# Attention blocks at a stride of five route tiles, P V in pairs, and keys and values of the next stage split around P_A

### What is the reference?

```python
h = x @ w_in[l] + b_in[l]      # q | k | v | gate_A | u | v_B | gate_B | route_A | route_B
y_a = swa_sinks(q, k, v, sinks[l]) * silu(g_a)     # window 128, 8 query heads, 2 kv heads of 64
y_b = chunked_sgu(gelu(u_b), gelu(v_b), ...) * silu(g_b)
merged = sigmoid(r_a) * (y_a @ p_a[l]) + sigmoid(r_b) * (y_b @ p_b[l])
out = merged @ w_out[l] + b_out[l]
x = layernorm(ALPHA * x + out, ln_g[l], ln_b[l])
```

### Which lines change?

From stage 4 on, a block of attention starts every five route tiles instead of every four, so the last block's third and fourth scores and its norm stand in P_B (behind tiles 1, 3 and 5). P V of blocks 0 and 1 stands behind route tile 14, that of blocks 2 and 3 behind the fourth q tile of the next stage, with the odd block's bank taken from the scores' pool. Keys of the next stage move ahead of P_A, values stay behind it, and the two share one weight slab that is loaded ahead of P_A's. P_B may use seven banks instead of five. Two of the four x gains of ScalarE move from P_B to route tiles 8 and 13. In the first four stages the stride stays four. The copies that carry the last block's keys and values to the next stage are issued by GpSimd ahead of P_A, and keys wait for their own copy alone.

```diff
-            seq += [(s + 1, S_Q)] * later + [(s, S_PA)] + [(s + 1, S_KV)] * later + [(s, S_WO), (s, S_WO + 1)]
+            seq += [(s + 1, S_Q), (s + 1, S_KV)] * later + [(s, S_PA), (s, S_WO), (s, S_WO + 1)]
...
     def attn_at(s, i):
-        o = 0 if s < EARLY else 1
-        pv = [j for j in range(4) if 4 * j + 8 + o == i]
-        turn = [j for j in range(4) if 4 * j + 6 + o == i]
-        norm = [j for j in range(4) if 4 * j + 3 == i]
-        sc = [(j, c) for j in range(4) for c in range(4) if 4 * j - 1 + c == i]
+        if s < EARLY:
+            pv = [j for j in range(4) if 4 * j + 8 == i]
+            turn = [j for j in range(4) if 4 * j + 6 == i]
+        else:
+            pv = {14: [0, 1], 23: [2, 3]}.get(i, [])
+            turn = [j for j in range(4) if 5 * j + 7 == i]
+        n = 4 if s < EARLY else 5
+        norm = [j for j in range(4) if n * j + 3 == i]
+        sc = [(j, c) for j in range(4) for c in range(4) if n * j - 1 + c == i]
...
-    def last_pv(s):
-        return "q", 0 if s < EARLY else 1
...
     def turn_at(s, here):
-            at = (("pb", 0), ("pb", 2), ("pb", 4), ("pb", 6))
+            at = (("pb", 0) if s < EARLY else ("r", 8), ("pb", 2) if s < EARLY else ("r", 13), ("pb", 4), ("pb", 6))
...
     # TensorE
         def q_part(s):
             for c in range(4):
                 features(s, S_Q, c, ("q", s, c), q_mm, q_ev(s, c), pool=wide(s, "Q2"))
                 if s > 0:
                     extra(s - 1, ("q", c))
+                    attn(s - 1, 20 + c)
...
         def pv(s, j):
-            b, freed = banks.take("O", ("pv", s, j), pvx_ev(s, j))
+            odd = s >= EARLY and j % 2 == 1
+            b, freed = banks.take("S2" if odd else "O", ("pv", s, j), pvx_ev(s, j))
...
         def merge(s, k, m):
-            b, freed = banks.take("W" if k == S_PB else wide(s), (k, s, m), out(s, m))
+            b, freed = banks.take(wide(s, "Q2" if k == S_PB else "W2"), (k, s, m), out(s, m))
...
             if s + 1 < NS:
                 q_part(s + 1)
+                k_part(s + 1)
             else:
-                pv(s, 3)
+                for c in range(4):
+                    attn(s, 20 + c)
             for m in range(8):
                 merge(s, S_PA, m)
             if s + 1 < NS:
-                kv_part(s + 1)
+                v_part(s + 1)
...
     # ScalarE
             for m in range(8):
+                if m % 2:
+                    attn(s, 16 + m // 2)
                 extra(s, ("pb", m))
             if s + 1 < NS:
                 q_part(s + 1)
+                k_part(s + 1)
             for m in range(8):
                 extra(s, ("pa", m))
-            ahead = 3 if s < EARLY else 5
-            for i in range(ahead):
-                seed_out(s, i)
-            if s + 1 < NS:
-                kv_part(s + 1)
-            for i in range(ahead, 8):
+            for i in range(8):
                 seed_out(s, i)
...
     # VectorE
-            if s + 1 < NS:
-                for c in range(4):
+            for c in range(4):
+                attn(s, 20 + c)
+                if s + 1 < NS:
                     extra(s, ("q", c))
-            else:
-                weigh(s, 3)
...
     # GpSimd
             for m in range(8):
                 extra(s, ("pb", m))
+                if m % 2:
+                    attn(s, 16 + m // 2)
...
             cast((S_Q, s + 1))
+            if s + 1 < NS:
+                kv_part(s + 1)
             for m in range(8):
                 extra(s, ("pa", m))
...
     # DMA queue (SyncE)
-                    if s >= EARLY:
-                        turn(s, i // 4)
+                if s >= EARLY and i in (4, 9, 14):
+                    turn(s, i // 5)
...
             load((S_PB, s))
+            if s >= EARLY:
+                turn(s, 3)
```

### Where does the old version spend its time?

How to read it: one execution, slowest core, us unless ns; L and a number is a source line. 1 busy time by engine, 2 the same in 40 slices (tenths; PEclk the granted TensorE clock), 3 DMA queues, 4 the chain that set the end, 5 groups by cost and what they waited for, 6 DMA issues and landing times.

```text
span 3340.6 us, 58868 instructions; the slowest of 8 cores (3308.8 to 3340.6 us)
## 1 busy us (share of the span) xinstructions
PE 3273.9 (98%) x16448; PEld 1499.8 (45%) x16448; DVE 2290.0 (69%) x5136; ACT 1990.5 (60%) x4463; POOL 902.6 (27%) x904
## 2 busy tenths in 40 slices
PE   5999999999999999999999999999999999999997
PEld 2444444444444444444444444444444444444443
DVE  3566777666676667776667767677766677676667
ACT  4555456666556655656655666566666566666653
POOL 1222241322322223312233212332213322133242
PEclk9999999999999999999999999999999999999999
DMA  9977956765766657666676665765566655577553
GB/s 189 204 216 150 250 167 193 218 179 174 197 189 213 172 179 214 191 187 183 193 221 191 175 193 171 229 208 165 178 182 218 218 167 177 177 214 218 164 164 118
DMA packets 329691, 635.55 MB, mean 190 GB/s; under 512 B 243360, under 2 KB 243872, under 8 KB 273952
## 3 DMA queue, kind: packets, MB, share of 16 engines
q1 hardware_dynamic: 324048, 602.21, 59.5%
q0 software_dynamic: 4320, 28.58, 5.4%
q10 hardware_dynamic: 1008, 0.99, 0.1%
HBM read 540.74 MB, written 61.87 MB: 180 GB/s over the span
## 4 chain that ended last, share of the span: by engine, by line
PE 89%; DMA 3%; DVE 3%; issue 2%; ACT 2%; POOL 1%; DVEq 0%; ACTq 0%; SPq 0%; POOLq 0%
PE ps L469 50%; PE ps L619 13%; PE ps L523 13%; PE ps L542 6%; PE ps L568 3%; PE ps L592 2%; PE ps L509 2%; DMA PT<-Pq 1%; PE ps L555 1%; DMA tRb<-wpk 1%; DMA xres<-x 1%; POOL Pq L1373 0%; ACT Pq L783 0%; POOL xres L1328 0%; DVE nmx L1038 0%
## 5 line engine op out<-in xcount | busy, mean ns | idle before, releaser
L469 PE MATMUL ps<-xT,ring 128*128 128x512 bf16 x8016 | 1855.2, 380 | 5.1 <-ACT tRb L893 4.0
L469 PEld LDWEIGHTS ps<-xT,ring 128*128 128x128 bf16 x8016 | 779.0, 98 | 929.6 <-issue 52.6
L1373 POOL TENSOR_TENSOR Pq<-Pq,rcp 128x512 bf16<-128x512 bf16 x256 | 261.3, 1041 | 1344.2 <-DVE rcp L1063 1344.2
L783 ACT ACTIVATE Pq<-ps,nmx 128x128 bf16<-128x128 f32 x1024 | 370.1, 372 | 281.3 <-DVE nmx L1041 277.7
L523 PE MATMUL ps<-ring,tRb 128*128 128x512 bf16 x2016 | 451.1, 385 | 1.1 <-DVE tRb L1106 1.1
L523 PEld LDWEIGHTS ps<-ring,tRb 128*128 128x128 bf16 x2016 | 198.3, 99 | 239.7 <-issue 33.7
L1038 DVE TENSOR_REDUCE nmx<-ps 128x2 f32<-128x256 f32 x512 | 217.6, 425 | 53.9 <-DVE ps L1034 1.4
L1034 DVE COPY_PREDICATED ps<-upper,ps 128x256 f32<-128x256 uint16 x496 | 208.9, 421 | 47.4 <-PE ps L568 43.8
L1326 POOL TENSOR_TENSOR xres<-xres,gb 128x512 f32<-128x512 f32 x144 | 179.2, 1272 | 229.0 <-DVE tRb L1106 228.9
L619 PE MATMUL ps<-gbT,ring 128*128 128x512 bf16 x1024 | 233.7, 379 | 0.0
L725 ACT ACTIVATE ps<-gb 128x512 f32<-128x512 f32 x256 | 146.9, 594 | 137.9 <-DVE tRa L1103 121.9
(11 more groups left out here) (135 smaller groups left out, 3951.2 us busy)
## 6 DMA issues: line engine op xcount, KB each, us to landing
ring<-ws SPq DMA_DIRECT2D x376, 1024.0 KB, 5.8
xres<-x SPq DMA_DIRECT2D x64, 512.0 KB, 10.3
y<-xres SPq DMA_DIRECT2D x60, 512.0 KB, 5.2
stg<-x SPq DMA_DIRECT2D x56, 512.0 KB, 5.1
ring<-wpk POOLq DMA_DIRECT2D x18, 1024.0 KB, 14.2
ws<-ring SPq DMA_DIRECT2D x18, 1024.0 KB, 14.5
ring<-ws SPq DMA_DIRECT2D x29, 512.0 KB, 3.8
gb<-wpk POOLq DMA_DIRECT2D x3, 1024.0 KB, 11.1
```

The source lines that it names most:

```text
L469: i = e.matmul(ps[b][:], sl[:, kc, col * 128:(col + 1) * 128], xT[:, kc, :], start=kc == 0, stop=kc == 7)
L783: e.activation(out=Pq[:, q, hk * 4 + c, :], in_=o[:, hk, 1, :], func=AF.Exp, scale=0.125, bias=nmx[:, q, i:i + 1], accum_out=den[:, q, i:i ...
L1373: e.tensor_tensor(out=p, in0=p, in1=r.unsqueeze(2).to_broadcast([128, 4, 128]), op=ALU.mult).then_inc(pn_ev.sem)
```

### How long did it take before?

| what | us |
|---|---|
| median of 3 runs | 3323.77 (3321.8 to 3325.03) |
| profiled execution | 3342.12 |
| its span on the slowest core (7) | 3340.6 |
| spans of the 8 cores | 3308.8 to 3340.6 |
| TensorE busy | 3273.9 (98%) |
| VectorE busy | 2290.0 (69%) |
| ScalarE busy | 1990.5 (60%) |
| GpSimd busy | 902.6 (27%) |

### What happened to the run time?

Slower: a run takes 4.7% more time than it did.

The changed kernel takes 3479.29 us against 3324.4 us: a ratio of 1.0466, with a 95% interval of 1.0448 to 1.0485. The forecast had the sign, and less than half of the size (3396). Some runs of either kernel are disturbed on four or all of the cores and take up to hundreds of us more, so ratios here are of undisturbed runs alone, and the two traces are compared on core 0 (cores 4 to 7 of the trace before show a clock of 0.988 to 0.990 against 0.995 to 0.996 of the others).

The account below looks back on a forecast made before the run. TensorE, busy 98% of the span, sets the time. Added gaps of 28 x 3.4 = 95 us, less 13 for pairs, less some 10 for a tighter VectorE chain, give about 72 us more: 3396 us, range 3345 to 3435.

Parts of the forecast that it names:

- the sign: Whole kernel: slower, with chances of 0.85 slower, 0.05 same and 0.10 faster.
- TensorE has no slack, so gaps add up: TensorE, busy 98% of the span: only its own instructions and new gaps in them count.
- P V in pairs saves 0.25 us a pair, 13 us in all: P V on TensorE: two back to back share one change of shape, saving 0.5 us a stage over 28 stages.
- VectorE's and ScalarE's chain to block 3's reciprocal: From P_B's start: VectorE some 9.0 us, x gain 1.45, reciprocal near 11.2, turned block near 16.7, masks near 18.1.
- that deduction: Sum of added time: some 10 us less, as the VectorE chain may run a little tighter than added up.
- The late P V of block 3 opens a gap of 3 us a stage: TensorE reaches P V of block 3 at 15.0 us from P_B's start, ends it near 18.5 instead of 15.3.
- The step that failed first: ScalarE in P_B: 1.45 us of x gain ahead of the sink's exponential, delaying block 3's reciprocal.
- The rest of the sum: P_A waits 0.5 us more in layer 0; values alone behind P_A use up the last merge's cover, 0.2 a stage.

### Why the forecast had the sign and missed the size

The main cause: with blocks of attention spread over five route tiles, block 3's last score is worked on by VectorE only near the end of P_B, 7.8 us behind its start. Two things queue behind that score, and both are wanted by TensorE within a few us: the last x gains of ScalarE, which the first q tile of the next stage reads, and the turned block 3, which P V reads behind the fourth q tile. TensorE was busy 98% of the time before, so each gap counts in full, and behind most of them it runs for some us at half its clock. With the stride set back to four, the turns and the x gains with it, and the rest of the change kept, the time was that of before (ratio 0.9994, 0.9978 to 1.0011). With the stride of five kept and only the last x gains moved ahead of that score, the time was 3454 us instead of 3479; with block 3's path also cut short, by leaving out most of its scaling, 3398.

- **TensorE has no slack, so gaps add up.** Right. The mean stage on one core went from 100.95 to 105.78 us, nearly all between the start of P_B and the start of P_A.
- **P V in pairs saves 0.25 us a pair, 13 us in all.** The size a pair was right (1.32 us for two single ones, 1.09 for a pair in the trace). As a saving of the whole it did not hold: with stride four and the pairs the kernel was not measurably faster than before. On core 0 the output projection waited 3.8 us more for the last merge, and route tiles 9.6 us more for ScalarE, together the size of the saving. The Trainium skill says of this in "TensorEngine Tiling (Array Packing)", section "Key Properties", that a change of tiling mode drains TensorE; that a pair, with one such change in and out instead of two, is the cheaper by 0.23 us agrees with it.
- **VectorE's and ScalarE's chain to block 3's reciprocal takes 11.2 us from the start of P_B, and 5.5 us from there to the turned block.** Near for the first and right for the second: 12.0 and 5.5 us measured in one stage. VectorE had four scores to work on from there, not the three that were counted (1.2 us each), and waited 1.1 us for the sink's exponential, where 1.45 were counted. The forecast took 10 us off its sum in case that chain ran tighter; it ran 0.8 us longer, and that deduction was wrong.
- **The late P V of block 3 opens a gap of 3 us a stage.** The size was near and the place was wrong: in the changed kernel that wait hardly appears (10.7 us in all, 9.2 of it a single one in the last stage), because TensorE is held earlier; in a stage that was looked at, block 3 was masked 0.9 us before TensorE came to it. Only with the x gains moved ahead of the last score did the gap show, with 83.2 us in all, 2.7 a stage and 9.2 in the last. Shortening this chain alone by leaving out most of GpSimd's scaling of block 3 changed nothing measurable in the changed kernel (1.0453 against 1.0466, intervals overlapping), and saved 56 us once the x gains were early.
- **The step that failed first: x gain.** The x gains are ScalarE's scaling of the next stage's input, in eight steps. The forecast counted 1.45 us of them ahead of the sink's exponential, and so as part of the chain to block 3. It did not ask who reads the result. The trace of before had the answer: the eight steps end at 1573.18 us, and the first q tile starts at 1573.37 and reads them one after another, the last some 1.5 us in; so the last one had 1.7 us to spare. In the changed kernel the last pair starts at 1724.43, 4.0 us behind the start of q, and the first q tile loses 3.4 to 4.1 us. This gap covers the one that was forecast, so that the two do not add up: with x gains early the time fell by only 25.6 us, to 3453.7.
- **The term that was missing: the clock.** The forecast priced its gaps at their idle time alone. Behind most of them the granted clock fell to its lower level for a while: in the changed kernel in 19 of 27 stages on one core (gaps of 1.7 to 2.5 us and then single matmuls 0.3 to 0.4 us apart), with the x gains early in 20 of 27 (2.0 to 2.8 us and 0.4 more), in the kernel before in none. On one core the mean fell from 0.996 to 0.985, by estimate worth 38.5 us over the span, some 1.4 a stage. With the x gains early, nine useless matmuls in the gap, which left its end about where it was, brought the clock back to 0.995 and took 31 us off (3453.7 to 3423). The Trainium skill, "TensorE: Matmul & The Clock Gate", section "Wait — 56ns, not 53.3ns?", has matmuls of 512 columns in a row 215.7 ns apart when TensorE is warm and 426.7 ns when it is cold; the trace agrees on the first (16 in 3.45 us, 216 ns each) and, with the x gains early, shows the keys' eight matmuls, partly at the lower level, in 2.96 instead of 1.73 us.
- **The rest of the sum, 0.5 us ahead of P_A in stages of layer 0 and 0.2 us ahead of the output projection.** The second is in the traces (from the values' start to the output projection's 2.0 us, 1.79 before, on one core). The first was not separated.

How the parts close on one core (3312.9 to 3455.8 us, 142.9 more, 9.3 of them in the last stage): idle time 96.5, of which the trace puts 79.7 down to x gain, 8.7 more to the turned blocks (7.3 of them in the last stage, which the forecast did not treat apart) and 3.8 more to the last merge; and 46.4 of added busy time, of which 38.5 is the clock by the estimate above. Part of the idle time at the q tile is counted as busy, since a lone matmul shows as 0.38 us where one in a row takes 0.216.

What stays open: why a larger part of the route tiles' waits for ScalarE shows in some kernels than in others (1.3 us before the change, 3.9 in the changed kernel, up to 14.7 with the stride set back, on single cores); whether the loss at stride five would go if block 3's last score and norm stood ahead of the masks of block 2, with the x gains early, which was not tried; and the 0.5 us ahead of P_A.

### What carries over to other kernels?

When work moves later in an engine's queue, list everything that stands behind it in the same queue, and for each item who reads it next and with how much slack; here four steps of x gain of 0.7 us each, the last with 1.7 us to spare before the change, set the time at 3479 us, where the chain to block 3 alone gives 3454. Two late results wanted one after another by the same engine overlap, so curing one uncovers the other: 25.6 us came back where 79 us of waits were removed. And price a gap on a saturated TensorE with its clock, here on average 1.4 us a stage on top of some 3 us of idle time.

### What did the hardware show?

With the stride of five, TensorE's granted clock fell to its lower level in 19 to 23 of 27 stages on the cores looked at (the changed kernel, and the one with early x gains), behind gaps of 1.7 to 2.8 us that were followed by single matmuls or pairs 0.3 to 0.4 us apart; gaps of 1.7 to 2.5 us also stood without a fall. In the stages shown it was at full level in and ahead of the gap. The loss was 1.7 us in one stage with the x gains early, and in the changed kernel 1.4 us a stage on average (an estimated 38.5 us on one core). Filling all but 1.0 us of such a gap with throwaway matmuls kept the clock up and made the kernel 31 us faster while it did more work.
